# Loading the late weights of an eight-core decoder step in pairs: one transfer, one signal, two neighbouring slots

## The chip, the cores and the metric

The kernel runs on the eight cores of one Trainium2 chip, each core with its own 64 prompt tokens, its own decode sequence and its own copy of the instruction streams. Cores do not talk to each other; all of them read all the weights. The metric is the device time of the slowest core in microseconds (us). An execution is timed as a whole, and one execution is also recorded by the hardware profiler.

## What is computed

One step of a single-layer hybrid decoder, in float32:

```python
u, q, k, v, f, g_ssm, g_att = split(rms_norm(x) @ w_in)
y_ssm = s5_branch(u, ...)            # diagonal state space, then GELU and a gate with w_glu
y_att = forgetting_attention(q, k, v, f)   # prompt: 512 keys; decode: 2048 cached keys + 4 new
merged = sigmoid(g_ssm) * (y_ssm @ w_br_ssm) + sigmoid(g_att) * (y_att @ w_br_att)
x = x + merged @ w_out
xn = rms_norm(x)
x = x + (silu(xn @ w_ffn_gate) * (xn @ w_ffn_up)) @ w_ffn_down
```

Each core holds 68 tokens (64 of the prompt, 4 of its decode sequence), and for keys, values and the state-space input a window of 516 tokens. The model width is 2048, the hidden width of the feed-forward part 5632.

## The kernel before

**Units.** All weights are cut into 464 *units* of 512 KB: 128 partitions by 1024 floats (4 KB a partition). They lie in DRAM one behind the other. Every unit goes through the same four steps. (1) SyncE (SP) issues the transfer into one of 14 raw slots (`load`, line 417, issue at line 420), and its landing is signalled on a semaphore of that slot, `weights_landed0` to `weights_landed13`. (2) ScalarE (ACT) copies it to a rounded high half (`hi_to`, line 436). (3) VectorE (DVE) subtracts to get the low half, written over the raw slot (`lo_to`, line 444). (4) TensorE (PE) multiplies: in `product`, four matmuls of 512 columns with the high half (lines 454, 455) and two with the low half (line 458), and then adds one to `weights_used`. A slot is free for its next unit when `weights_used` has passed the unit that lay in it.

**Order.** All engines take the units in one order, 0 to 463. Units 0 to 87 are the 48 of the wide window products (line 468, 48 matmuls each) with the projection `w_q` and the first 24 gate units between them. From unit 88 (`U_REST`) on come the rest of the gates (40 units, 88 to 127), `w_glu` (8), `w_br_ssm` (16), `w_br_att` (16), `w_out` (32), `w_up` (176, from unit 200; gate and up of the feed-forward part) and `w_down` (88, from unit 376). During units 88 to 151 PE also does the attention: prompt scores, turned probabilities and values (lines 1347, 1355, 1364), and for decoding 16 pages of keys (line 1381) and 16 of values (line 1464), 512 KB each, which GpSimd (POOL) fetches with indirect transfers (line 829) on a DMA queue of its own.

**Rings.** `RAW_SLOTS` and `RAW_PHASES` give the slots in turn, phase by phase. From unit 88 on ten slots go round: 2, 3, 0, 8, 9, 10, 11, 12, 13, 1. Slots 10 to 13 lie over the window's activations, and are free when 87 units are used and `x_own_copied` is 2. Four high-half buffers go round in the same way. So up to ten units are on the way or waiting at a time. ACT and DVE split units as far ahead as the high buffers allow (`ahead`), and their other work (softmax, gates, GELU) stands in the same stream between the splits.

**Queues.** Each engine runs its stream in order, so a wait holds up everything behind it. SP's stream from unit 88 on is nothing but waits and issues of units, and four stores of the output at the end.

Of the kernel before, what the change touches and what calls it, by code (L numbers as in the profile page):

```python
# [15 lines left out]
F32 = mybir.dt.float32  # L16
# [6 lines left out]
P = 128  # L23
# [14 lines left out]
UNIT = 1024  # L38
# [12 lines left out]
UD, UH, UF = KD // KU, KH // KU, KF // KU  # L51
UW = KD // KW
N_WIN, N_GATES, N_GLU, N_BR, N_OUT, N_FFN, N_DOWN = 24, 8, 2, 4, 4, 11, 4
Q_STEPS, G_STEPS = (33, 34, 35, 36, 37), tuple(range(39, 47))
Q_LAST, SMALL = Q_STEPS[-1], 3
G_EARLY = SMALL * len(G_STEPS)
# [21 lines left out]
def u_win(m):  # L78
    return PLACE["win", m]


def small_behind(m):

    end = u_win(m + 1) if m + 1 < N_WIN * UW else len(ORDER)
    return [(*ORDER[u], u) for u in range(u_win(m) + 1, end)]


U_REST = len(ORDER)
U_GLU = U_REST + N_GATES * UD - G_EARLY
U_BRS = U_GLU + N_GLU * UH  # L90
U_BRA = U_BRS + N_BR * UH
U_OUT = U_BRA + N_BR * UH
U_FFN = U_OUT + N_OUT * UD
U_DOWN = U_FFN + N_FFN * 2 * UD
N_UNITS = U_DOWN + N_DOWN * UF


RAW_SLOTS = (0, 1, 2, 3, 4, 5, 6, 7), (0, 1, 2, 3), (1, 2, 3, 0, 8, 9), (2, 3, 0, 8, 9, 10, 11, 12, 13, 1)
HI_SLOTS = (0, 1, 2, 3), (0, 1), (0, 1, 4, 5)
HS_STEP = 24  # L100
XO_STEP = 46
# [32 lines left out]
def slots(phases, starts):  # L134

    slot, before, last = [], [], {}
    for first, end, own in zip((0, *starts), (*starts, N_UNITS), phases):
        for n in range(first, end):
            s = own[(n - first) % len(own)]
            slot.append(s)  # L140
            before.append(last.get(s))
            last[s] = n
    return slot, before
# [13 lines left out]
def page_ring():  # L157

    slot = [i % K_RING for i in range(N_PAGES)] + [i % V_RING for i in range(N_PAGES)]
    before = [max((j for j in range(i) if slot[j] == slot[i]), default=None) for i in range(2 * N_PAGES)]  # L160
    return slot, before, [slot[:i + 1].count(slot[i]) for i in range(2 * N_PAGES)]


def two_pi_parts():
# [12 lines left out]
def build(nc, a):  # L177
# [3 lines left out]
    def at(name, shape, dt, off):  # L181
        n = 4
        for d in shape[1:]:
            n *= d
        assert off + n <= limit, (name, off + n - limit)
        return nc.alloc_sbuf_tensor_at(name, shape, dt, offset=base + off)
# [197 lines left out]
    raw_at = [o_ring + i * SLOT for i in range(ring_r)] + [o_hs + i * SLOT for i in range(4)] \  # L384
        + [o_u, o_u + SLOT] + [o_ring_x + i * SLOT for i in range(4)]
    hi_at = [o_ring + (ring_r + i) * SLOT for i in range(ring_h)] + [o_xo, o_xo + SLOT, o_hi_x, o_hi_x + SLOT]
    w_raw = [at(f"w_raw{i}", [P, UNIT], F32, o) for i, o in enumerate(raw_at)]
    w_lo = [at(f"w_lo{i}", [P, UNIT], F32R, o) for i, o in enumerate(raw_at)]
    w_hi = [at(f"w_hi{i}", [P, UNIT], F32R, o) for i, o in enumerate(hi_at)]
    over_b, in_window = raw_at[8:10], raw_at[10:] + hi_at[4:]  # L390
    raw_slot, raw_before = slots(RAW_SLOTS, RAW_PHASES)
    hi_slot, hi_before = slots(HI_SLOTS, HI_PHASES)
    first_ahead, ahead = units_ahead(hi_before)

    page_slot, page_before, page_times = page_ring()

    ps = nc.alloc_psum_tensor("ps", [P, 8, 512], F32)
# [3 lines left out]
    s_landed = [sem(f"weights_landed{i}") for i in range(len(w_raw))]  # L401
    s_hi, s_lo, s_used = sem("weights_hi"), sem("weights_lo"), sem("weights_used")
    s_bu = sem("bu_summed")
    times_loaded = [raw_slot[:n + 1].count(raw_slot[n]) for n in range(N_UNITS)]

    def slot_free(eng, n, before, offset):

        if before is not None:
            eng.wait_ge(s_used, before + 1)
        elif offset in over_b:  # L410
            eng.wait_ge(s_bu, KH)
        elif offset in in_window:
            eng.wait_ge(s_used, U_REST - 1)
            eng.wait_ge(s_xo, 2)

    def load(sp, n, src):

        s = raw_slot[n]
        slot_free(sp, n, raw_before[n], raw_at[s])
        sp.dma_start(w_raw[s][:, :], src).then_inc(s_landed[s], 16)  # L420

    class Splits:


# [4 lines left out]
    def hi_to(act, last):  # L429

        while hi_done.next <= last:
            n, hi_done.next = hi_done.next, hi_done.next + 1
            s = raw_slot[n]
            act.wait_ge(s_landed[s], 16 * times_loaded[n])
            slot_free(act, n, hi_before[n], hi_at[hi_slot[n]])
            act.activation(w_hi[hi_slot[n]][:, :], w_raw[s][:, :], ACT.Copy).then_inc(s_hi, 1)  # L436

# [179 lines left out]
    with nc.Block() as block:  # L617

        @block.sync
        def _(sp):  # L620

            def load_x(c):
                sp.dma_start(x_raw[:, 4 * c:4 * c + 4, :], a["x_t"][:, 4 * c:4 * c + 4, :]).then_inc(s_x[c], 16)

            sp.dma_start(vecs[:, :], a["vecs"]).then_inc(s_vecs, 16)
            load_x(0)
            sp.dma_start(w_f[:, :, :], a["w_f"]).then_inc(s_in, 16)
            sp.dma_start(sel_f[:, :], a["sel_f"]).then_inc(s_in, 16)
            load(sp, u_win(0), a["w_kvu"][0])
            load_x(1)  # L630
            sp.dma_start(disc[:, 0:3, :], a["ssm"]).then_inc(s_disc, 16)
            load_x(2)
            load(sp, u_win(1), a["w_kvu"][1])
            load_x(3)
            for m in range(2, N_WIN * UW):
                if m == B_STEP:

                    sp.wait_ge(s_ws, W_STEPS // 2)
                    sp.dma_start(b_t[:, :, :, :], a["b_t"]).then_inc(s_disc, 16)
                if m == C_STEP:  # L640

                    sp.wait_ge(s_ws, W_STEPS)
                    sp.dma_start(c_t[:, :, :, :], a["c_t"]).then_inc(s_tab, 16)
                load(sp, u_win(m), a["w_kvu"][m])
                if m == 3:
                    sp.dma_start(ident[:, :], a["ident"]).then_inc(s_tab, 16)
                    sp.dma_start(bf_row[:, :], a["b_f"]).then_inc(s_tab, 16)
                    sp.dma_start(b_state[:, :, :, :], a["b_state"]).then_inc(s_tab, 16)
                for kind, n, u in small_behind(m):
                    load(sp, u, a["w_q" if kind == "q" else "w_gate"][n])  # L650
            for n in range(G_EARLY, N_GATES * UD):
                load(sp, U_REST + n - G_EARLY, a["w_gate"][n])
            for n in range(N_GLU * UH):
                load(sp, U_GLU + n, a["w_glu"][n])
            for n in range(N_BR * UH):
                load(sp, U_BRS + n, a["w_br_ssm"][n])
            for n in range(N_BR * UH):
                load(sp, U_BRA + n, a["w_br_att"][n])
            for n in range(N_OUT * UD):
                load(sp, U_OUT + n, a["w_out"][n])  # L660
            for n in range(N_FFN * 2 * UD):
                load(sp, U_FFN + n, a["w_up"][n])
            for n in range(N_DOWN * UF):
                load(sp, U_DOWN + n, a["w_down"][n])
            for t in range(N_DOWN):
                sp.wait_ge(s_y, t + 1)
                sp.dma_start(a["y_out"][:, t * NT:(t + 1) * NT], y_out[:, t * NT:(t + 1) * NT]).then_inc(s_yout, 16)

            sp.wait_ge(s_yout, 16 * N_DOWN)
            sp.wait_ge(s_out, 16 * 3)  # L670
            for e in range(2):
                sp.wait_ge(s_vout[e], 16 * HEADS // 2)
# [181 lines left out]
        def _(act):  # L854
# [17 lines left out]

            window_hi(0)
            hi_to(act, u_win(0))
            window_hi(1)
            squares(0)
            window_hi(2)
            hi_to(act, u_win(1))
            window_hi(3)
            squares(1)  # L880
            hi_to(act, u_win(2))
            squares(2)
            hi_to(act, first_ahead)
# [1333 lines left out]
```

## Time and profile before

| | us |
|---|---|
| median of 3 runs (lowest to highest) | 1109.03 (1107.33 to 1114.68) |
| the profiled execution | 1106.32 |
| its span, slowest core (core 1) | 1104.5 |
| spans of the eight cores | 1095.9 to 1104.5 |
| PE busy | 1028.7 (93%) |
| DVE busy | 839.0 (76%) |
| ACT busy | 606.4 (55%) |
| granted TensorE clock, all cores (mean) | 0.980 to 0.985 |

A unit that waits in a slot costs nothing; what matters is which engine or transfer the end of a stage waits for. The share of the 16 DMA engines is given by stretch. Where it is 1.00, transfers stand in line; where it is lower, they have pauses.

### The profile page before, as it was taken

What the parts mean: (1) busy time and instruction counts of PE and PEld (TensorE: products, weight loads), DVE (VectorE), ACT (ScalarE), POOL (GpSimd) and SP (SyncE); (2) the same over time, 40 slices, a digit from 0 to 9 for tenths busy, and PEclk for the clock granted to TensorE, in tenths of its full rate; (3) what the DMA queues carried; (4) which work ended last, traced back from release to release, by engine and by line L of the source; (5) the groups of instructions that cost most, each with busy time, mean ns of one, the idle gap of its engine ahead of it and who ended that gap; (6) DMA issues with size and microseconds to landing.
All of it is one profiled execution on the core that took longest, in us unless ns stands there. A gap on an engine that the chain in (4) does not pass through costs nothing.

```text
span 1104.5 us, 15949 instructions; the slowest of 8 cores (1095.9 to 1104.5 us)
## 1 busy us (share of the span) xinstructions
PE 1028.7 (93%) x6196; PEld 698.6 (63%) x6196; DVE 839.0 (76%) x1073; ACT 606.4 (55%) x737; POOL 241.6 (22%) x374
## 2 busy tenths in 40 slices
PE   5999999999989897799888998999999999999998
PEld 4799999999877676455554554544444444444444
DVE  5987778645998699565655998888778778877876
ACT  5513344233443334454774776877767666766665
POOL 2584440566200795122220000000000000000000
PEclk9999999999999998899989999999999999999999
DMA  9422140223655456998999999999999999999996
GB/s 273 136 76 77 58 134 20 78 77 119 208 192 174 163 201 158 320 309 286 298 296 329 310 333 329 325 335 325 332 333 327 334 327 327 327 332 331 333 323 232
DMA packets 75451, 270.63 MB, mean 245 GB/s; under 512 B 10140, under 2 KB 10308, under 8 KB 74540
## 3 DMA queue, kind: packets, MB, share of 16 engines
q1 hardware_dynamic: 68976, 251.12, 69.6%
q0 software_dynamic: 5248, 18.22, 5.4%
q8 instruction: 49, 0.80, 0.3%
q10 hardware_dynamic: 1152, 0.28, 0.1%
q14 instruction: 26, 0.21, 0.1%
HBM read 268.40 MB, written 1.18 MB: 244 GB/s over the span
## 4 chain that ended last, share of the span: by engine, by line
PE 44%; DMA 31%; DVE 16%; ACT 5%; issue 3%; SPq 1%; POOL 0%; DVEq 0%; POOLq 0%; ACTq 0%
PE ps L468 19%; DMA w_raw<-w_up 15%; DMA w_raw<-w_down 8%; DVE w_lo L444 8%; PE ps L458 7%; PE ps L454 6%; PE ps L455 5%; ACT w_hi L436 4%; DMA w_raw<-w_gate 3%; DMA x_raw<-x_t 2%; DMA page<-cache_v,idx 1%; PE ps L1195 1%; DMA w_raw<-w_out 1%; PE ps L1364 1%; PE ps L1209 1%
## 5 line engine op out<-in xcount | busy, mean ns | idle before, releaser
L444 DVE TENSOR_TENSOR w_lo<-w_raw,w_hi 128x1024 fp32r<-128x1024 f32 x464 | 572.1, 1244 | 223.8 <-ACT w_hi L436 217.7
L436 ACT ACTIVATE w_hi<-w_raw 128x1024 fp32r<-128x1024 f32 x464 | 489.3, 1059 | 446.8 <-PE ps L468 143.2
L468 PE MATMUL ps<-xn_hi,w_hi 128*128 128x258 f32 x768 | 163.1, 294 | 2.0 <-DVE stage L1752 1.9
L468 PE MATMUL ps<-xn_lo,w_hi 128*128 128x258 f32 x768 | 158.1, 288 | 0.1
L454 PE MATMUL ps<-w_hi,x_hi 128*68 128x512 f32 x352 | 140.3, 399 | 4.1 <-ACT w_hi L436 3.5
L455 PE MATMUL ps<-w_hi,x_lo 128*68 128x512 f32 x352 | 138.5, 394 | 0.0
L468 PEld LDWEIGHTS ps<-xn_hi,w_hi 128*128 128x128 f32 x768 | 123.3, 195 | 6.5 <-DVE stage L1752 2.5
L468 PEld LDWEIGHTS ps<-xn_lo,w_hi 128*128 128x128 f32 x768 | 121.9, 194 | 0.6 <-DVE xn_lo L1666 0.3
L458 PE MATMUL ps<-w_lo,x_hi 128*68 128x512 f32 x352 | 115.8, 410 | 6.2 <-DVE w_lo L444 1.9
L468 PE MATMUL ps<-xn_hi,w_lo 128*128 128x258 f32 x768 | 102.5, 287 | 5.1 <-DVE w_lo L444 5.1
L468 PEld LDWEIGHTS ps<-xn_hi,w_lo 128*128 128x128 f32 x768 | 97.7, 192 | 5.9 <-DVE w_lo L444 5.5
L458 PEld LDWEIGHTS ps<-w_lo,x_hi 128*68 128x68 f32 x352 | 39.2, 138 | 66.4 <-DVE w_lo L444 58.4
L454 PEld LDWEIGHTS ps<-w_hi,x_hi 128*68 128x68 f32 x352 | 48.5, 138 | 48.0 <-ACT w_hi L436 17.2
L454 PE MATMUL ps<-w_hi,h_hi 128*68 128x512 f32 x176 | 70.2, 399 | 2.1 <-ACT w_hi L436 1.7
L455 PE MATMUL ps<-w_hi,h_lo 128*68 128x512 f32 x176 | 69.1, 393 | 0.0
L455 PEld LDWEIGHTS ps<-w_hi,x_lo 128*68 128x68 f32 x352 | 48.7, 138 | 27.2
L458 PE MATMUL ps<-w_lo,h_hi 128*68 128x512 f32 x176 | 57.9, 410 | 3.0
L454 PEld LDWEIGHTS ps<-w_hi,h_hi 128*68 128x68 f32 x176 | 24.2, 138 | 26.8 <-ACT w_hi L436 9.5
L458 PEld LDWEIGHTS ps<-w_lo,h_hi 128*68 128x68 f32 x176 | 19.6, 137 | 33.2 <-DVE w_lo L444 29.8
L454 PE MATMUL ps<-w_hi,xn_hi 128*68 128x512 f32 x80 | 31.9, 399 | 4.8 <-DVE c_row L1886 4.8
L454 PE MATMUL ps<-w_hi,xo_hi 128*68 128x512 f32 x80 | 34.6, 433 | 0.0
L829 POOL DMA_INDIRECT page<-cache_k,idx x16 | 20.2, 1261 | 58.8 <-PE ps L1381 57.7
(405 smaller groups left out, 1315.5 us busy)
## 6 DMA issues: line engine op xcount, KB each, us to landing
w_raw<-w_up SPq DMA_DIRECT2D x176, 512.0 KB, 12.7
w_raw<-w_down SPq DMA_DIRECT2D x88, 512.0 KB, 12.8
w_raw<-w_gate SPq DMA_DIRECT2D x64, 512.0 KB, 6.9
w_raw<-w_kvu SPq DMA_DIRECT2D x48, 512.0 KB, 4.2
w_raw<-w_out SPq DMA_DIRECT2D x32, 512.0 KB, 9.1
w_raw<-w_q SPq DMA_DIRECT2D x16, 512.0 KB, 4.9
w_raw<-w_br_ssm SPq DMA_DIRECT2D x16, 512.0 KB, 10.1
w_raw<-w_br_att SPq DMA_DIRECT2D x16, 512.0 KB, 6.7
```

The costliest lines, as they stand in the source:

```text
L436: act.activation(w_hi[hi_slot[n]][:, :], w_raw[s][:, :], ACT.Copy).then_inc(s_hi, 1)
L444: eng.tensor_tensor(w_lo[s][:, :], w_raw[s][:, :], w_hi[hi_slot[n]][:, :].bitcast(F32), ALU.subtract)\
L454: pe.matmul(out, hi(KU * j + kt), whi[:, cols], start=j == 0 and kt == 0, stop=False)
L455: pe.matmul(out, lo(KU * j + kt), whi[:, cols], start=False, stop=False)
L458: mm = pe.matmul(out, hi(KU * j + kt), wlo[:, kt * NT:(kt + 1) * NT], start=False, stop=j == units - 1 and kt == KU - 1)
L468: mm = pe.matmul(ps[:, bank + half, 0:HT], w[:, kt * P:(kt + 1) * P], x[:, s * KW + kt, half * HT:(half + 1) * HT], start=first, stop=last ...
L829: pool.indirect_dma_start(page[page_slot[i]][:, :], None, a["cache_k" if i < N_PAGES else "cache_v"], bass.IndirectOffsetOnAxis(ap=idx[:, ...
L1195: mm = pe.matmul(ps[:, 5, m * 16 * BLOCKS:(m + 1) * 16 * BLOCKS], pw_nat[:, w % 2, s, g, :, :].rearrange("p c n -> p (c n)"), u_nat[:, w / ...
L1209: mm = pe.matmul(ps[:, 4 + c, 0:4 * OWN], b_t[:, t, c, :], uz[:, t, :, :].rearrange("p j n -> p (j n)"), start=True, stop=True)
L1364: mm = pe.matmul(ps[:, 7, h * OWN_P:(h + 1) * OWN_P], v_nat[:, h // 4, b, h % 4 * P:(h % 4 + 1) * P], prob_t[:, b, 64 * e:64 * e + 64], st ...
```

## The change

From unit 88 on SP issues one transfer for two units, 2n and 2n + 1, into two slots that lie side by side (1 MB, 128 partitions by 2 by 1024 floats), with one signal on the first slot's semaphore. It waits until both slots are free. ACT waits for that one signal before it splits either unit. The slot tables are put in pairs: 2 and 3, 8 and 9, 0 and 1, 10 and 11, 12 and 13. The work of ACT, DVE, PE and POOL and its order stay as they are.

```diff
-RAW_SLOTS = (0, 1, 2, 3, 4, 5, 6, 7), (0, 1, 2, 3), (1, 2, 3, 0, 8, 9), (2, 3, 0, 8, 9, 10, 11, 12, 13, 1)
+RAW_SLOTS = (0, 1, 2, 3, 4, 5, 6, 7), (0, 1, 2, 3), (1, 2, 3, 8, 9, 0), (2, 3, 8, 9, 0, 1, 10, 11, 12, 13)
...
+def loads(slot):
+
+    of = [slot[n] if n < U_REST else slot[n - n % 2] for n in range(N_UNITS)]
+    count, seen = [], {}
+    for n in range(N_UNITS):
+        if n < U_REST or n % 2 == 0:
+            seen[of[n]] = seen.get(of[n], 0) + 1
+        count.append(seen[of[n]])
+    return of, count
...
-    w_raw = [at(f"w_raw{i}", [P, UNIT], F32, o) for i, o in enumerate(raw_at)]
+    w_two = [at(f"w_two{i}", [P, 2, UNIT], F32, raw_at[i]) for i in range(0, len(raw_at), 2)]
+    w_raw = [w_two[i // 2][:, i % 2, :] for i in range(len(raw_at))]
...
-    times_loaded = [raw_slot[:n + 1].count(raw_slot[n]) for n in range(N_UNITS)]
+    landed_on, times_loaded = loads(raw_slot)
...
+    def load_two(sp, n, src):
+
+        s = raw_slot[n]
+        slot_free(sp, n, raw_before[n], raw_at[s])
+        slot_free(sp, n + 1, raw_before[n + 1], raw_at[s + 1])
+        sp.dma_start(w_two[s // 2][:, :, :], src.rearrange("a p n -> p a n")).then_inc(s_landed[s], 16)
...
-            act.wait_ge(s_landed[s], 16 * times_loaded[n])
+            act.wait_ge(s_landed[landed_on[n]], 16 * times_loaded[n])
...
-            for n in range(G_EARLY, N_GATES * UD):
-                load(sp, U_REST + n - G_EARLY, a["w_gate"][n])
+            for n in range(G_EARLY, N_GATES * UD, 2):
+                load_two(sp, U_REST + n - G_EARLY, a["w_gate"][n:n + 2])
...
-            for n in range(N_DOWN * UF):
-                load(sp, U_DOWN + n, a["w_down"][n])
+            for n in range(0, N_DOWN * UF, 2):
+                load_two(sp, U_DOWN + n, a["w_down"][n:n + 2])
```

The same is done to the loops over `w_glu`, `w_br_ssm`, `w_br_att`, `w_out` and `w_up`.

SP's stream at unit 88, before: units 88 to 97. The number behind `w_raw` is the slot, `x_own_copied` marks the four that need the window's space, and each waits for the one unit that lay in its slot.

```order
L420 DMA w_raw2_179<-w_gate 128x1024 [waits weights_used]
L420 DMA w_raw3_180<-w_gate 128x1024 [waits weights_used]
L420 DMA w_raw0_177<-w_gate 128x1024 [waits weights_used]
L420 DMA w_raw8_185<-w_gate 128x1024 [waits weights_used]
L420 DMA w_raw9_186<-w_gate 128x1024 [waits weights_used]
L420 DMA w_raw10_187<-w_gate 128x1024 [waits x_own_copied,weights_used]
L420 DMA w_raw11_188<-w_gate 128x1024 [waits x_own_copied,weights_used]
L420 DMA w_raw12_189<-w_gate 128x1024 [waits x_own_copied,weights_used]
L420 DMA w_raw13_190<-w_gate 128x1024 [waits x_own_copied,weights_used]
L420 DMA w_raw1_178<-w_gate 128x1024 [waits weights_used]
```

The same ten units in the changed kernel:

```order
L439 DMA w_two2_178<-w_gate 128x2x1024 [waits weights_used]
L439 DMA w_two8_181<-w_gate 128x2x1024 [waits weights_used]
L439 DMA w_two0_177<-w_gate 128x2x1024 [waits weights_used]
L439 DMA w_two10_182<-w_gate 128x2x1024 [waits weights_used,x_own_copied]
L439 DMA w_two12_183<-w_gate 128x2x1024 [waits weights_used,x_own_copied]
```

Slot 1, which unit 87 held, was loaded last of the ten and is now in the third transfer. By the tables the five transfers wait for the use of units 83, 85, 87, 86 and 86; before, the ten waited for 82, 83, 84, 85, 86, four times 86, and 87. As SP goes in order, the window's four slots now come behind the use of unit 87.

ACT's stream a little later, before: the splits of units 99 to 103.

```order
L436 ACTIVATE w_hi5_210<-w_raw3_180 128x1024 [waits weights_used,weights_landed3]
L436 ACTIVATE w_hi0_205<-w_raw0_177 128x1024 [waits weights_used,weights_landed0]
L436 ACTIVATE w_hi1_206<-w_raw8_185 128x1024 [waits weights_used,weights_landed8]
L436 ACTIVATE w_hi4_209<-w_raw9_186 128x1024 [waits weights_used,weights_landed9]
L436 ACTIVATE w_hi5_210<-w_raw10_187 128x1024 [waits weights_used,weights_landed10]
```

The same splits in the changed kernel:

```order
L455 ACTIVATE w_hi5_203<-w_two2_178 128x1024 [waits weights_used,weights_landed2]
L455 ACTIVATE w_hi0_198<-w_two8_181 128x1024 [waits weights_used,weights_landed8]
L455 ACTIVATE w_hi1_199<-w_two8_181 128x1024 [waits weights_used,weights_landed8]
L455 ACTIVATE w_hi4_202<-w_two0_177 128x1024 [waits weights_used,weights_landed0]
L455 ACTIVATE w_hi5_203<-w_two0_177 128x1024 [waits weights_used,weights_landed0]
```

The order of the splits is unchanged; two neighbours now wait for the same signal.

## Rows read from the trace of the kernel before

**Rows 1.** The page: DMA share and GB/s in 40 equal slices of the span

```profile
DMA  9422140223655456998999999999999999999996
GB/s 273 136 76 77 58 134 20 78 77 119 208 192 174 163 201 158 320 309 286 298 296 329 310 333 329 325 335 325 332 333 327 334 327 327 327 332 331 333 323 232
```

**Rows 2.** Busy time by stretch, core 1 (stretch, length, engines, clock, DMA share, GB/s)

```profile
431.80:435.30 3.50, 3.50 (x31) 3.50 (x30) 2.32 (x4) 0.00 (x0) 0.75 (x2) 1.00 0.55 59
...
470.00:570.00 100.00, 89.72 (x746) 52.19 (x746) 64.22 (x85) 63.75 (x79) 21.27 (x20) 0.94 0.95 295
570.00:600.00 30.00, 25.60 (x255) 13.41 (x258) 15.53 (x17) 13.12 (x13) 6.46 (x7) 0.97 1.00 329
...
665.00:946.00 281.00, 269.37 (x1106) 136.68 (x1105) 225.81 (x209) 198.69 (x208) 0.00 (x0) 1.00 1.00 330
```

**Rows 3.** Who waited for whom, 665 to 1100 us (total us, times, longest)

```profile
ACT w_hi L436 <- DMA w_raw<-w_up: 73.8, 138, 1.4
ACT w_hi L436 <- DMA w_raw<-w_down: 43.7, 83, 1.3
...
ACT w_hi L436 <- PE ps L458: 6.9, 14, 0.8
```

**Rows 4.** The issues of `w_up`: ns of one, first and last start; us to landing

```profile
L420 SPq DMA_DIRECT2D w_raw<-w_up x176: 327/328/328, 665.4 to 945.0; - x176
...
w_raw<-w_up SPq DMA_DIRECT2D x176, 512.0 KB, 12.7
```

**Rows 5.** Stretches near the end: core 1, then its neighbour, core 0

```profile
1091.00:1094.00 3.00, 2.90 (x12) 1.30 (x11) 2.45 (x2) 2.21 (x3) 0.00 (x0) 1.00 0.88 354
...
1090.00:1097.00 7.00, 6.95 (x31) 4.21 (x32) 6.06 (x5) 4.25 (x4) 0.00 (x0) 1.00 0.27 108
```

**Rows 6.** The chain of waits around unit 88 (start us, us, what)

```profile
427.97 7.30 PE ps L468 x48
...
440.33 20.68 DMA w_raw<-w_gate
461.03 1.06 ACT w_hi L436
462.12 1.23 DVE w_lo L444
...
464.00 3.67 PE ps L1364 x16
```

**Rows 7.** SP's issues from the first window slot on: core 1, then core 0

```profile
431.79 7.04 SPq L420 DMA_DIRECT2D w_raw<-w_gate  x7
...
437.75 12.48 SPq L420 DMA_DIRECT2D w_raw<-w_gate  x10
```

**Rows 8.** ACT's splits of units 100 (core 0) and 101 (core 1)

```profile
460.88 1.05 ACT L436 ACTIVATE w_hi<-w_raw 128x1024 fp32r<-128x1024 f32 x1
...
463.56 1.06 ACT L436 ACTIVATE w_hi<-w_raw 128x1024 fp32r<-128x1024 f32 x1 [1.47 <-DMA w_raw<-w_gate]
```

**Rows 9.** Transfers of units issued in 470:543, 580:600 and 100:248, us to landing

```profile
L420 SPq DMA_DIRECT2D w_raw<-w_gate x19: 327/328/328, 470.3 to 519.2; - x19
...
DMA to landing us min/median/max: 5.1/7.8/9.1
...
DMA to landing us min/median/max: 8.4/12.7/15.2
...
DMA to landing us min/median/max: 3.2/3.4/9.0
```

**Rows 10.** ACT's splits of two successive units in the pages of values

```profile
578.38 1.06 ACT L436 ACTIVATE w_hi<-w_raw 128x1024 fp32r<-128x1024 f32 x1 [1.06 <-PE ps L458]
580.49 1.06 ACT L436 ACTIVATE w_hi<-w_raw 128x1024 fp32r<-128x1024 f32 x1 [1.05 <-PE ps L458]
```

**Rows 11.** The last units, core 1

```profile
1094.30 5.02 DVE L444 TENSOR_TENSOR w_lo<-w_raw,w_hi 128x1024 fp32r<-128x1024 f32 x4 [0.43 <-ACT w_hi L436]
...
1097.00 1.06 ACT L436 ACTIVATE w_hi<-w_raw 128x1024 fp32r<-128x1024 f32 x1 [0.20 <-DMA w_raw<-w_down]
...
1098.39 0.63 PE L458 MATMUL ps<-w_lo,h_hi 128*68 128x512 f32 x2
1098.86 0.39 PE L454 MATMUL ps<-w_hi,h_hi 128*68 128x512 f32 x1
...
1099.78 0.63 PE L458 MATMUL ps<-w_lo,h_hi 128*68 128x512 f32 x2
```

**Rows 12.** A transfer of 1 MB in the light part of the kernel

```profile
b_t<-b_t SPq DMA_DIRECT2D x1, 1024.0 KB, 4.7
```

More of the change, by code:

```diff
@@ L650, in _ @@
                     load(sp, u, a["w_q" if kind == "q" else "w_gate"][n])
-            for n in range(G_EARLY, N_GATES * UD):
-                load(sp, U_REST + n - G_EARLY, a["w_gate"][n])
[L653 to L662, printed above, removed]
-            for n in range(N_DOWN * UF):
-                load(sp, U_DOWN + n, a["w_down"][n])
+            for n in range(G_EARLY, N_GATES * UD, 2):
+                load_two(sp, U_REST + n - G_EARLY, a["w_gate"][n:n + 2])
+            for n in range(0, N_GLU * UH, 2):
+                load_two(sp, U_GLU + n, a["w_glu"][n:n + 2])
+            for n in range(0, N_BR * UH, 2):
+                load_two(sp, U_BRS + n, a["w_br_ssm"][n:n + 2])
+            for n in range(0, N_BR * UH, 2):
+                load_two(sp, U_BRA + n, a["w_br_att"][n:n + 2])
+            for n in range(0, N_OUT * UD, 2):
+                load_two(sp, U_OUT + n, a["w_out"][n:n + 2])
+            for n in range(0, N_FFN * 2 * UD, 2):
+                load_two(sp, U_FFN + n, a["w_up"][n:n + 2])
+            for n in range(0, N_DOWN * UF, 2):
+                load_two(sp, U_DOWN + n, a["w_down"][n:n + 2])
             for t in range(N_DOWN):
```

## The prediction

> **What bounds the kernel now.** I read the page's slices first. From the slice at 442 us on, the DMA engines are busy nine tenths or more and move some 300 to 335 GB/s [rows 1]. Units 88 to 463 all load in this part. Then the stretches: 0.95 of DMA time in 470:570, 1.00 in 570:600, 1.00 at 330 GB/s in 665:946 [rows 2]. The waits agree: from 665 us ACT waits for landings 221 times, 117.5 us in all, against 6.9 us for PE [rows 3]. A unit takes 279.6 / 175 = 1.60 us there [rows 4], and PE needs 1.39 (one low half to the next, 1098.39 to 1099.78) [rows 11]. So two thirds of the units run at the pace of the memory. Who sets that pace shows at the end: when core 0 moved only 108 GB/s, core 1 moved 354 in 0.88 of the time, which is 402 while busy [rows 5]. Its engines can do 402 and get 330 while the neighbour loads too. A saving in the number of transfers does not touch that.
>
> Two places are not of this kind. Around unit 88 the chain goes through PE's last window product (427.97 to 435.27) and then through one landing, that of unit 100: 20.68 us in flight, then ACT at 461.03, DVE, and PE's values at 464.00 [rows 6]. From there to about 570 PE sets the pace, with DMA at 0.95.
>
> **The change part by part.**
>
> *Issues.* 376 issues of 0.328 us become 188, on an SP that waits for slots between them. SP is on no chain; 0 us. That holds as long as an issue is shorter than 1.6 us.
>
> *The pace of the memory.* Same bytes, same 4 KB rows in DRAM, half as many transfers and signals. The nearest row is the 1.00 of 665:946 [rows 2]: the engines have no pause in which a larger transfer could save. I take 0. From below: one megabyte landed in 4.7 us where traffic was light, two units one after the other need 2 x 3.2 [rows 9, 12], so a pair could save 1.7 us of somebody's time; with 12.7 / 1.6 = 8 units in flight an eighth of it, 0.21 us, could be the engines', 188 x 0.21 = 40 us. From above, two read streams half a megabyte apart may share the memory worse; the slices of that part spread from 323 to 335 GB/s [rows 1], 1% either way of the mean, or 4 us on 420.
>
> *Slots come free in pairs.* The first unit of a pair is issued when PE has used one more unit, and it lands with its partner. Take the ring: ten slots, so ten of PE's steps from one use of a slot to the next.
> In 665:946 that is 10 x 1.60 = 16 us. A pair needs 4.7 to land when nothing is ahead of it, then two splits of ACT (2.1), DVE's second (1.2), PE's last product (1.4): 9.4 us. 6.6 us remain in which the transfers can stand in line, so the DMA does not run dry. 0 us.
> In 470:543 SP issues 19 gate units in 48.9 us [rows 9], 2.7 us a unit, so the ring takes 27. In flight 7.8 [rows 9] plus a partner (2.7), then 4.7 of splits and product, and the head start of up to three units that ACT has (8.1): 23.3. Covered by 3.7 us; 0 us, and this is the thin place (below).
>
> *The start at unit 88.* SP issued four window slots from 431.79 on [rows 7] and had unit 92 in flight. Now the third pair, units 92 and 93, waits for PE's last window product (435.27 [rows 6]), and the window slots queue behind it on SP: 3.5 us later. What the DMA did in this time is the price: in 431.80:435.30 it moved 59 GB/s, 0.2 MB [rows 2], that is 0.4 unit, and unit 92 before it: 1.4 units x 1.6 = 2.2 us at most. At least 0: core 0 began the same batch at 437.75, 6 us after core 1 [rows 7], and split unit 100 at 460.88 against 461.03 [rows 6, 8]. In core 0 the pages may have been later too, so I take the middle, **+1.1**.
>
> *Unit 100 waits for unit 101.* They now share a signal. On core 1 unit 101 was split at 463.56 on landing [rows 8], 2.5 us after 100. ACT is held on its first wait, the DVE step and the turned probabilities behind it with it, so PE's values move from 464.0 to 466.5: **+2.5**. From then on PE sets the pace, and with ten full slots nobody can catch up. From about 570 the DMA does, also without pauses to catch up in. The shift lasts to the end. At least 0, if PE turns out to be held by something else at 464; at most 3.2, two transfers' time, if a page goes between the two.
>
> *The end.* Units 462 and 463 land together at 1097.00 [rows 11]. Then ACT 1.07, DVE 1.24, PE's low half of 462 (0.47), all of 463 (1.39): 1101.2. Now PE ends at 1099.78 + 0.47 = 1100.25. **+1.0**; between 0.5, if the last pair lands earlier as its neighbour idles, and 1.5.
>
> *Slots 8 and 9 four units earlier (units 36 to 38).* Unit 36 waits for the summed inputs instead of unit 32, a step of PE right behind it, with three products in hand: 0.
>
> Sum: 1.1 + 2.5 + 1.0 = 4.6 us. Against the profiled execution, 1106.3 + 4.6 = 1110.9; this one lies 2.7 below the median, so 1109.0 + 4.6 = **1113.6, say 1114**.
>
> **A rule against the sum.** The rows have the memory's pace unmoved by the size of a transfer. The Trainium skill, "DMA: Bandwidth & Descriptors", Rules for kernel authors, asks for at least 1 MiB per DMA for full bandwidth, and under Bandwidth it measures 341 GB/s at that size on one core alone. By its fit of 2.0 us plus bytes over 436 GB/s a unit costs 3.2 us and a pair 4.4; the trace has 3.2 and 4.7, so the fit agrees on a single transfer, and an estimate by it would give 2.0 us a pair back if transfers ran one by one. No row shows them one by one here.
>
> **The rivals.**
>
> *A: larger transfers move faster.* A pair saves time of the engines, and the pace of 1.60 falls towards PE's 1.39. For it: 402 GB/s are possible [rows 5], and 6.4 against 4.7 us. Against it: the 402 came with an idle neighbour, with the same half-megabyte transfers. If a third of the 40 us came, 13 us: 1114 - 13 = 1101. The skill's rule above is this rival. 10%.
>
> *B (slower): the ring gets too short among the pages of values.* In 570:600 ACT takes a unit each 2.1 us [rows 10], the ring is 21 us. In flight 12.7 [rows 9], plus the partner with a page between them (2 x 1.6 = 3.2), two splits (2.3) and two products with their pages (4.2): 22.4. With the longest landing, 15.2, it is 24.9. Above 21 PE waits for each pair: (24.9 - 21) / 10 x 32 units (128 to 159) = 12.5 us. Against it: DMA is at 1.00 in this stretch, so a late PE loses nothing while the line is not empty. It decides where the DMA share falls below the 0.95 to 1.00 of now. Time: 1109 + 4.6 + 12.5 = 1126. 17%.
>
> *C: nothing shows.* Unit 100 is not what held PE, core 0's case holds for the start, and the end is within a run's noise: 1109 to 1110. 18%.
>
> **How the numbers follow.** My case 55%, C 18%, B 17%, A 10%. What a measurement of this kernel can tell from no change is about 1%, 11 us: below 1098 is faster, above 1120 slower. Case A gives 1101, and more of it (up to 40 us) goes below 1098: faster 7%. Case B is above 1120 nearly always: 16%, and my case and C hardly: slower 17%. The rest, 76%, is within 1%. The range: below, C with the memory 1% better and the lowest run (1109 - 4 - 2) = 1103; above, B's 1126. Most of A's stronger forms and B's worse ones stay outside, under 2 in 10.
>
> **What would show it.** The pace: `w_up` units at 1.60 us, GB/s 330 and DMA 1.00 from 665 us on; 1.55 or less speaks for A. Landing of a pair: about 11 to 12 us after its issue. ACT's first split after unit 99 at 463 to 466 us instead of 461.03, and then all stages 3 to 4 us later with no step between. DMA share of 470:570 and 570:600 as now; 0.90 or less, and ACT waiting for landings there, is B. Last landing to last low half: 4.2 us instead of 3.3. The prediction is wrong if the pace moves, or if the shift at unit 100 is gone by 600 us.

## The result: 0.55% slower, and the profile after

| us | before | after |
|---|---|---|
| median (lowest to highest), 14 runs each on one chip | 1110.28 (1107.33 to 1151.46) | 1116.03 (1113.61 to 1117.12) |
| the profiled execution | 1106.32 | 1113.71 |
| its span, slowest core | 1104.5 | 1111.9 (core 5) |

In some executions the cores of one die show a lower granted clock and the time is some per cent longer; the ratios, and the means over executions further below, leave those out. The ratio is 1.0055 [1.0043, 1.0066], 6.1 us. It lies within the 1% that the prediction counts as no change, though its interval does not reach 1.

The page of the changed kernel, DMA share and GB/s in 40 slices:

```profile
DMA  8422130224554555998989999999999999999995
GB/s 265 139 77 77 58 134 20 77 77 133 193 189 171 169 175 140 322 321 290 302 278 334 325 331 330 327 334 322 331 324 334 323 332 326 332 330 326 333 324 209
```

Against [rows 1] the slices from 665 us on read nearly the same; the lowest slice after 442 us is 278 (556 to 584 us, where the pages of values begin) instead of 286 (497 to 525 us, in the pages of keys), with two slices of 8 in the DMA row where one stood. By stretch, the slowest core (stretch, length, busy time of PE, PEld, DVE, ACT, POOL, clock, DMA share, GB/s):

```profile
470.00:570.00 100.00, 91.22 (x713) 53.78 (x713) 64.15 (x84) 60.77 (x69) 19.06 (x17) 0.93 0.92 297
570.00:600.00 30.00, 26.65 (x291) 14.55 (x294) 15.67 (x18) 14.83 (x23) 8.68 (x9) 0.94 1.01 322
665.00:946.00 281.00, 267.02 (x1096) 138.20 (x1094) 218.34 (x206) 188.91 (x207) 0.00 (x0) 1.00 1.00 328
```

The share of 470:570 fell from 0.95 (core 1) to 0.92 (core 5), as a mean over the eight cores from 0.97 to 0.94; 328 GB/s stand where [rows 2] have 330. The page's issues of `w_up` (KB each, us to landing):

```profile
w_two<-w_up SPq DMA_DIRECT2D x88, 1024.0 KB, 11.3
```

Who waited for whom, 665 to 1100 us (us in total, times, longest):

```profile
ACT w_hi L455 <- DMA w_two<-w_up: 88.5, 78, 2.3
ACT w_hi L455 <- DMA w_two<-w_down: 49.8, 42, 2.3
```

ACT waits about half as often as in [rows 3], each time a little over twice as long, 138.3 us instead of 117.5: it still runs at the pace of the memory. The largest difference arises at the start. The chain of waits around unit 88 (start us, us, what), core 5, and behind it SP's first six issues and ACT's splits of units 100 and 101 in order of time:

```profile
423.47 10.01 DMA w_two<-w_gate
...
445.84 21.36 DMA w_two<-w_gate
...
467.29 1.06 ACT w_hi L455
```

```profile
423.47 19.52 SPq L439 DMA_DIRECT2D w_two<-w_gate  x6
...
467.29 2.00 ACT L455 ACTIVATE w_hi<-w_two 128x1024 fp32r<-128x1024 f32 x2 [2.90 <-DMA w_two<-w_gate]
```

In [rows 6] the transfer of unit 100 was issued at 440.33, took 20.68 us, and its split began at 461.03. Here the pair 100 and 101 is issued at 445.84, takes 21.36, and the split begins at 467.29. It is tempting to take the 5.5 us between the two issues as a late issue, but [rows 6] are core 1 and these rows are core 5, and the cores of one execution are that far apart. Core 5 of the kernel before, its issue of unit 100 and its split:

```profile
445.95 0.33 SPq L420 DMA_DIRECT2D w_raw<-w_gate  x1
...
461.76 1.06 ACT L436 ACTIVATE w_hi<-w_raw 128x1024 fp32r<-128x1024 f32 x1 [0.43 <-DMA w_raw<-w_gate]
```

So core 5 issued unit 100 at the same time in both kernels and split it 5.5 us later. Means over the eight cores of the two profiles are better evidence (us, before and then after): unit 88 is issued at 412.3 and 423.4, unit 92 at 430.9 and 436.6, unit 100 at 442.6 and 444.2; the split of unit 99 begins at 456.7 and 460.3, of 100 at 460.0 and 465.8, of 101 at 462.6 and 466.8. The first transfers leave much later, the queue behind them is late by then, and unit 100 waits 1.6 us more than its neighbour 101 on top. The shift of the mean is 3.7 us at unit 131, 5.1 at 199, 6.1 at 463 and 6.3 at the end.

The last landing and PE's last low half, core 5:

```profile
1102.54 2.01 ACT L455 ACTIVATE w_hi<-w_two 128x1024 fp32r<-128x1024 f32 x2 [0.46 <-DMA w_two<-w_down]
...
1107.17 0.63 PE L477 MATMUL ps<-w_lo,h_hi 128*68 128x512 f32 x2
```

From landing to low half 4.6 us, against 2.8 in [rows 11] (1097.00 to 1099.78). Three pairs landed here in 5 us and DVE had six subtractions in a row. Over the cores whose last landing is recorded, from the last landing to the end of the span is 7.8 to 8.1 us (means of each profile, all runs below included) where the last two units are waited for separately and 9.0 to 9.6 where one wait is for both: 1.4 us more.

### The profile page after: what moved, and what is told of

Same layout as the page of the kernel before. It is cut to its first block, busy times and chain, and to the rows that moved or that the text cites. A ratio compares the mean times of both kernels' runs of the same rounds, so it can differ in the third digit from the quotient of the medians.

```text
span 1111.9 us, 15947 instructions; the slowest of 8 cores (1100.6 to 1111.9 us)
## 1 busy us (share of the span) xinstructions
PE 1025.6 (92%) x6196; PEld 701.6 (63%) x6196; DVE 827.8 (74%) x1073; ACT 591.0 (53%) x737; POOL 243.7 (22%) x374
## 2 busy tenths in 40 slices
DMA packets 72443, 270.61 MB, mean 243 GB/s; under 512 B 7132, under 2 KB 7300, under 8 KB 71532
## 4 chain that ended last, share of the span: by engine, by line
PE 43%; DMA 32%; DVE 16%; ACT 5%; issue 3%; SPq 1%; DVEq 0%; ACTq 0%
PE ps L487 18%; DMA w_two<-w_up 15%; DVE w_lo L463 9%; DMA w_two<-w_down 8%; PE ps L477 7%; PE ps L473 6%; PE ps L474 5%; DMA w_two<-w_gate 4%; ACT w_hi L455 4%; DMA w_two<-w_out 2%; DMA x_raw<-x_t 2%; DMA w_two<-w_br_att 1%; PE ps L1214 1%; PE ps L1383 1%; PE ps L1228 1%
## 5 line engine op out<-in xcount | busy, mean ns | idle before, releaser
L463 DVE TENSOR_TENSOR w_lo<-w_two,w_hi 128x1024 fp32r<-128x1024 f32 x464 | 560.4, 1241 | 242.0 <-ACT w_hi L455 233.3
L455 ACT ACTIVATE w_hi<-w_two 128x1024 fp32r<-128x1024 f32 x464 | 473.7, 1054 | 466.9 <-PE ps L487 136.5
L477 PEld LDWEIGHTS ps<-w_lo,x_hi 128*68 128x68 f32 x352 | 42.9, 138 | 58.6 <-DVE w_lo L463 39.5
L474 PEld LDWEIGHTS ps<-w_hi,h_lo 128*68 128x68 f32 x176 | 24.3, 138 | 13.9
## 6 DMA issues: line engine op xcount, KB each, us to landing
w_two<-w_br_ssm SPq DMA_DIRECT2D x8, 1024.0 KB, 12.5
```

The costliest lines, as they stand in the source:

```text
L463: eng.tensor_tensor(w_lo[s][:, :], w_raw[s][:, :], w_hi[hi_slot[n]][:, :].bitcast(F32), ALU.subtract)\
L474: pe.matmul(out, lo(KU * j + kt), whi[:, cols], start=False, stop=False)
L477: mm = pe.matmul(out, hi(KU * j + kt), wlo[:, kt * NT:(kt + 1) * NT], start=False, stop=j == units - 1 and kt == KU - 1)
```

## The experiments

They ran on three other chips: `e_order`, `e_signals`, `e_early` and `e_late` on one, `e_from98` on another, all others on the third. The kernel before takes 1098 to 1100 us on each, and each kernel has five rounds against it on its own chip. The ratio is too coarse to part steps of 2 us, so a second measure is read from every profile: when ACT starts the split of a unit, as the mean over the eight cores, minus the same of the kernel before run again (`r_before`, one execution on the third of these chips). I take odd units, since the first unit of a pair waits for the second by nature. Cores of one kernel differ by 2.5 to 6 us (one standard deviation), so a mean is good to about 2 us, and all share the one execution of the kernel before. Even the same kernel differs between chips: the profile of the kernel before on the first chip, held against `r_before`, reads +2.0 at unit 131, +3.6 at 199 and +7.0 at the end. The last column is therefore a third measure, without a profile: the span as the mean over the cores and over all executions that the ratio counts, minus the same of the kernel before run beside it on the same chip, with its 95% interval. The profile of `r_before` has a mean span that is 2.7 us longer than the kernel before takes by this measure on the chip of `e_order`, 2.6 longer than on that of `e_from98` and 0.6 longer than on its own. So the profile columns of the four on the first of these chips, and of `e_from98`, read too small by about 2 us at the end, and by an unknown part of it earlier.

| kernel | ratio | unit 131 | 145 | 199 | 463 | end | end, all executions |
|---|---|---|---|---|---|---|---|
| `r_before` | 1.0014 [0.9981, 1.0048] | 0 | 0 | 0 | 0 | 0 | +0.5 ± 1.1 |
| `r_after` | 1.0047 [1.0017, 1.0077] | +5.5 | +5.1 | +7.9 | +7.6 | +8.0 | +7.1 ± 1.2 |
| `e_order`: new slots, single | 1.0030 [1.0018, 1.0043] | +2.4 | +2.1 | +2.1 | +0.5 | +0.4 | +2.3 ± 0.8 |
| `e_signals`: wait for two, then single | 1.0059 [1.0042, 1.0075] | +5.0 | +4.6 | +5.3 | +3.6 | +3.8 | +6.1 ± 1.0 |
| `e_joint`: single, ACT waits for two | 1.0034 [1.0000, 1.0069] | +3.2 | +2.5 | +3.4 | +2.1 | +2.5 | +4.2 ± 1.0 |
| `e_start`: pairs in 88 to 127 | 1.0035 [1.0010, 1.0060] | +6.0 | +6.0 | +5.3 | +4.5 | +4.6 | +4.6 ± 1.1 |
| `e_early`: pairs in 88 to 199 | 1.0087 [1.0067, 1.0108] | +5.6 | +4.8 | +7.2 | +4.9 | +5.1 | +7.9 ± 1.6 |
| `e_late`: pairs from 200 | 1.0023 [1.0006, 1.0040] | +0.4 | -0.3 | -0.5 | -2.9 | -2.4 | +0.8 ± 1.1 |
| `e_window`: window's slots first | 1.0068 [1.0034, 1.0102] | +7.7 | +7.3 | +9.8 | +7.3 | +7.8 | +6.3 ± 1.1 |
| `e_from98`: pairs from 98 | 1.0061 [1.0037, 1.0085] | +2.5 | +2.0 | +4.3 | +1.6 | +1.9 | +4.9 ± 1.0 |
| `e_rows`: rows of 8 KB | 0.9988 [0.9958, 1.0018] | +4.0 | +3.9 | +8.5 | -2.2 | -1.7 | -0.6 ± 0.9 |
| `e_best`: 8 KB from 200, single ahead | **0.9933 [0.9910, 0.9957]** | +1.3 | +0.7 | +1.2 | -8.0 | -7.6 | -7.0 ± 1.0 |

The two kernels themselves, run again as controls:

> The kernel before again, for a trace on the chip of the experiments, and as a measure of what a ratio of two equal kernels is: 1.000. Two ratios of this size that differ by less than it shows are one value.

> The changed kernel again, on the chip of the experiments. Pairs for units 88 to 199 alone had 1.0087 and pairs from unit 200 alone 1.0023. If the two add up, this is 1.011. If the first measurement holds on every chip, 1.0055, and then pairs in the feed-forward part give something back once there are pairs ahead of them.

Measured: 1.0014 and 1.0047. The kernel before differs from itself by 0.14%, so 0.1 or 0.2% says nothing here. The changed kernel lies nearer to the 1.0055 of the first chip than to the sum of its two parts, 1.011; by the last column the parts add up to 7.9 + 0.8 = 8.7 against 7.1, the same within the intervals.

**Which part of the change costs at the start?** Each experiment has a predicate that says which units go in pairs; for the others the two transfers are issued one by one. For `e_order` it is never true:

```diff
+def paired(n):
+    return False
...
+        if not paired(n):
+            load(sp, n, src[0])
+            load(sp, n + 1, src[1])
+            return
```

> All transfers are single units with their own signals as before; only the changed slot order stays, by which the window's four slots come behind slot 1, that is behind the use of unit 87. My sum has the late start at 1.1 us (0 to 2.2): ratio to before 1.001, 1.000 to 1.002. If the whole shift at unit 100 came from the late start, it would be 1.003 and ACT's split of unit 100 would be 4 us later. If the slots' order does nothing: 1.000.

In the next, SP waits for both slots as the change does, but then issues two transfers with a signal each:

```diff
+        if not paired(n):
+            slot_free(sp, n, raw_before[n], raw_at[s])
+            slot_free(sp, n + 1, raw_before[n + 1], raw_at[s + 1])
+            for i in range(2):
+                sp.dma_start(w_raw[s + i][:, :], src[i]).then_inc(s_landed[s + i], 16)
+            return
```

> SP waits for both slots of a pair, then issues two single transfers with a signal each. The late start and the late freeing of slots stay, the shared landing goes. My theory: the shared signal costs 2.5 us at unit 100 and 1.0 at the end, so 3.5 of the 6 us go: ratio 1.001 to 1.003. Rival, that slots coming free in pairs is what costs: as the change, 1.0055.

Measured: the new order alone 1.0030 and +2.4 us at unit 131; with the wait for both slots 1.0059 and +5.0 us, nearly the +5.5 of the whole change. Both miss what was expected: the order costs more than the 1.001 (2.3 us at the end over all executions), and the second gives the rival's number, not 1.001 to 1.003. The issue times agree (means over the cores, `e_order` and then `e_signals`, same chip): unit 88 at 411.8 and 424.3, unit 92 at 430.4 and 437.4. Stretches of core 1, the kernel before run again, then `e_order`, then `e_signals` (columns as above):

```profile
407.00:442.00 35.00, 28.67 (x171) 22.33 (x170) 33.59 (x33) 13.80 (x14) 21.13 (x15) 0.95 0.59 169
470.00:570.00 100.00, 89.71 (x743) 51.75 (x742) 63.38 (x86) 63.49 (x80) 21.96 (x20) 0.93 0.96 312
```

```profile
407.00:442.00 35.00, 28.82 (x172) 22.49 (x172) 33.58 (x32) 12.86 (x13) 21.11 (x15) 0.95 0.53 147
```

```profile
407.00:442.00 35.00, 27.75 (x157) 22.13 (x156) 32.37 (x32) 11.90 (x12) 21.71 (x17) 0.90 0.49 150
470.00:570.00 100.00, 89.71 (x745) 52.05 (x733) 64.87 (x87) 63.98 (x80) 21.01 (x20) 0.95 0.94 310
```

Over all cores the mean of 407:442 is 176, 160 and 142 GB/s (147 in the change): 35 us x 34 GB/s = 1.2 MB, 2.3 units of the memory's time, 3.6 us, are not moved there with the wait for two. (`r_before` is the highest of the single kernels; on the first chip the means are 169 and 143, 26 GB/s.) In 442:470 the DMA engines are full (0.99 or 1.00 in all), so it isn't made up there, and in 470:570 kernels with the late issue have a lower share (0.91 to 0.94), not a higher one.

**Does the shared signal cost by itself?** Here the transfers stay single and early (the window's slots in front of 0 and 1), and ACT waits for both landings.

```diff
-            act.wait_ge(s_landed[landed_on[n]], 16 * times_loaded[n])
+            for k in (n, n + 1 - 2 * (n % 2)) if n >= U_REST else (n,):
+                act.wait_ge(s_landed[landed_on[k]], 16 * times_loaded[k])
```

> Single transfers, each issued as soon as its own slot is free, window slots ahead of slots 0 and 1; but ACT waits for both landings of a pair before it splits either. The shared signal alone, without late issue. Prediction's steps: 2.5 at unit 100 and 1.0 at the end, ratio 1.003. What the experiments now say: at unit 100 to 145 at most 1 us, some 2 to 3 us more between units 146 and 200, 1.2 at the end: 1.003 to 1.0045, with ACT's split of unit 130 within 1 us of before. If the shared signal is free: 1.000.

Measured: 1.0034, +3.2 us at unit 131, where the same order with separate signals has +0.4 (`e_late`, which is single up to unit 199) and +1.3 (`e_best`, likewise). So the shared wait costs 1.9 to 2.8 us when the issue is early. That is the size of the prediction's step, and not the at most 1 us at unit 130 that was expected just before the run. ACT's splits of core 1, in `e_joint` and then in `e_signals`:

```profile
458.83 2.00 ACT L465 ACTIVATE w_hi<-w_two 128x1024 fp32r<-128x1024 f32 x2 [0.83 <-issue]
465.61 2.01 ACT L465 ACTIVATE w_hi<-w_two 128x1024 fp32r<-128x1024 f32 x2 [2.78 <-issue]
```

```profile
462.75 1.06 ACT L466 ACTIVATE w_hi<-w_two 128x1024 fp32r<-128x1024 f32 x1 [0.17 <-DMA w_two<-w_gate]
466.28 1.06 ACT L466 ACTIVATE w_hi<-w_two 128x1024 fp32r<-128x1024 f32 x1 [2.47 <-DMA w_two<-w_gate]
467.71 1.06 ACT L466 ACTIVATE w_hi<-w_two 128x1024 fp32r<-128x1024 f32 x1 [0.38 <-DMA w_two<-w_gate]
```

Two splits run together after one wait in the first, and each has its own in the second. The two costs do not add: late issue alone 5.0, shared signal alone 3.2, both 5.5. At the end, over all executions and with the 1.4 of the tail taken off where the last landing is shared: 6.1, 2.8 and 5.7.

**Where do the pairs cost?** The same edit with other bounds in the predicate (88 to 127; 88 to 199; from 200, with the window's slots in front):

> Pairs only for the rest of the gates, units 88 to 127; all later transfers single. Theory: the late issue at the start costs 5 us at unit 130, and with single transfers after it nothing is added and nothing comes back: ratio 1.0045. Rival: the cost lies in the later stages with pages of values and w_out, then 1.001 to 1.002.

> Pairs only for units 88 to 199, single units for w_up and w_down. My theory: the start and unit 100, 3.6 to 4.6 us, stay to the end, ratio 1.0035 to 1.0045; the last landing to the end as before. If the feed-forward part were able to catch up, 1.000 to 1.002.

> Pairs only from unit 200 on (w_up and w_down); before that single units, and the window's slots ahead of slots 0 and 1. My theory: only the end costs, +1.0 us, ratio 1.001, and a w_up unit takes 1.60 us as before. If larger transfers changed the pace of the memory by 0.5 percent either way, this would be -2 or +2 us more: 0.999 or 1.003.

Measured: all kernels with pairs from unit 88 on are 4.0 to 7.7 us late at unit 131, those that are single there 0.4 to 2.4. Pairs from unit 200 on alone give 1.0023, hardly more than the kernel before against itself, and +0.8 us at the end, no more than the tail. Pairs up to 199 alone give 1.0087, twice what was expected and more than the whole change (1.0055 and 1.0047). The last column shows that this is no gain of the late pairs: +7.9 ± 1.6 against +7.1 ± 1.2. The ratios part because the kernel before beside `r_after` had 5 of 29 executions with two or four cores at a granted clock of about 0.96 (1104.8 to 1109.9 us); beside `e_early` it had none.

A second place shows in the columns 145 and 199. Kernels with joined transfers and late issue also in units 128 to 199 lose 2.3 to 2.8 us more there (`r_after`, `e_early`, `e_window`, `e_from98`; `e_rows` 4.6). The six others change by -0.7 to +0.9, among them `e_signals`, with the same waits for two slots but a signal each. It takes both, then. In the first chip's two profiles the shift grows by 1.6 in this place, and the last column has 4.6 for pairs up to 127 and 7.9 for pairs up to 199. ACT's waits for `w_out` in 600:665, core 1, in the kernel before run again and then in `r_after`:

```profile
ACT w_hi L436 <- DMA w_raw<-w_out: 5.5, 12, 1.0
```

```profile
ACT w_hi L455 <- DMA w_two<-w_out: 9.9, 10, 2.0
ACT w_hi L455 <- PE ps L477: 8.3, 14, 2.2
ACT w_hi L455 <- DMA w_two<-w_br_ssm: 3.9, 1, 3.9
```

The waits are there, but the mean DMA share of this stretch is 0.99 before and 0.98 after, 0.65 us. That is not the whole of 2.8. In `r_after` 0.6 of it is there at unit 165 and 2.4 at 185, so most arises among the 32 units of `w_out` (168 to 199); in `e_rows` all 4.6 is there at unit 155. Which wait starts it stays open.

**Can the slot order mend it?** With pairs, the window's slots ahead of slots 0 and 1:

```diff
-RAW_SLOTS = ... (2, 3, 8, 9, 0, 1, 10, 11, 12, 13)
+RAW_SLOTS = ... (2, 3, 8, 9, 10, 11, 12, 13, 0, 1)
```

> The change with the window's four slots ahead of slots 0 and 1, so that they no longer wait for the use of unit 87. With single transfers the order cost 3.3 us (1.003). If the queue behind unit 87 is what costs, this is 3.3 us faster than the changed kernel. If the pairs' late issue covers it, within 1 us of it.

and, with the same order, units 88 to 97 single and pairs from unit 98 (`return n >= U_REST + 10`):

> As the window's slots first, with pairs, but units 88 to 97 are brought as single transfers again and pairs begin at unit 98. If the lateness of the change arises in the first ten units, where the slots come free one by one while the queue is dry, ScalarE's split of unit 130 starts at most 2 us later than in the kernel before, and the time is 1.001 to 1.003 of it. If it arises from the slots that come free in pairs in all of the stretch up to about 470 us, the split of unit 130 starts 3 to 5 us later and the time is 1.005 or more. The tail costs about 1 us in either case, as with all pairs at the end.

Measured: the order alone mends nothing with pairs (1.0068). In its profile two cores ran at a clock of 0.96 instead of 0.98; the other six are late by 6.2 us at unit 130, in `r_after` by 5.9. With ten single units first, the shift at 131 falls to 2.5, so by the profiles half of the start's cost or more comes from these ten. It is 1.3 at unit 99, 3.8 at 100 and 2.7 at 101: the first shared landing shows as the prediction had it. But the ratio, 1.0061, is no better than the change's. The profile's +1.9 at the end is one of those that read too small; against the kernel before on its own chip it is +4.9 ± 1.0, where all pairs have 6.3 and 7.1. So ten single units save 1 to 2 us at the end, each difference good to 1.5, and pairs behind them cost about 3.5 besides the tail, at the first shared landing and in units 146 to 199. Of the two cases written down before the run neither holds alone: the later one has the time, the first nearly the shift.

**Is it the size of a transfer or the length of its rows?** So far a transfer of 1 MB has the same rows of 4 KB as two of 512 KB. Here two units lie interleaved in DRAM, so that each partition of a pair is one row of 8 KB. The host only lays the weights out; the 24 gate units ahead of unit 88 are read out of the same layout one by one.

```diff
+    for name in ("w_gate", "w_glu", "w_br_ssm", "w_br_att", "w_out", "w_up", "w_down"):
+        shared[name] = np.ascontiguousarray(shared[name].reshape(-1, 2, P, UNIT).transpose(0, 2, 1, 3))
...
-        sp.dma_start(w_two[s // 2][:, :, :], src.rearrange("a p n -> p a n")).then_inc(s_landed[s], 16)
+        sp.dma_start(w_two[s // 2][:, :, :], src).then_inc(s_landed[s], 16)
```

> The change with the two units of a pair interleaved in DRAM, partition by partition, so that each partition reads one row of 8 KB instead of two of 4 KB half a megabyte apart. My theory: the memory is shared by two cores and its pace does not depend on the rows, as the changed kernel. Rival: longer rows move faster, then a unit in the feed-forward part takes under 1.57 us, and the whole is 5 us or more faster than the changed kernel.

and only `w_up` and `w_down` in this form, everything before unit 200 single, the window's slots in front:

> Single transfers up to unit 199, window slots ahead of slots 0 and 1, and from unit 200 on pairs that are interleaved in DRAM, rows of 8 KB. In the run with such rows from unit 88 on the feed-forward part moved 340 GB/s against 331: 264 units x 1.585 x 9/340 = 11 us less, and 1.2 more at the end: 10 us faster than before, ratio 0.991. If the gain there was only the making up of a lost start, 1.000.

The packets on the page of the kernel before run again, of the changed kernel on the first chip, and of `e_rows`:

```profile
DMA packets 75451, 270.63 MB, mean 247 GB/s; under 512 B 10140, under 2 KB 10308, under 8 KB 74540
```

```profile
DMA packets 72443, 270.61 MB, mean 243 GB/s; under 512 B 7132, under 2 KB 7300, under 8 KB 71532
```

```profile
DMA packets 48379, 270.61 MB, mean 247 GB/s; under 512 B 7132, under 2 KB 7300, under 8 KB 23404
```

The change took away only 75451 - 72443 = 3008 packets, all under 512 B: sixteen for each of 188 transfers less. The rows remained. With 8 KB they are halved. What that does, in 700:900: the kernel before run again, `r_after`, `e_rows` (all core 1), the last with its row of 600:665:

```profile
700.00:900.00 200.00, 193.57 (x801) 100.72 (x800) 161.20 (x144) 139.37 (x143) 0.00 (x0) 1.00 1.01 330
```

```profile
700.00:900.00 200.00, 193.58 (x795) 100.35 (x796) 157.54 (x144) 134.60 (x143) 0.00 (x0) 1.00 1.00 331
```

```profile
600.00:665.00 65.00, 63.24 (x312) 37.24 (x304) 57.47 (x62) 44.07 (x50) 0.00 (x0) 1.00 0.91 315
700.00:900.00 200.00, 195.12 (x822) 105.84 (x821) 162.22 (x148) 138.52 (x148) 0.00 (x0) 1.00 1.00 341
```

Means over the cores: 331, 333 and 340 GB/s. From unit 201 to 463 `e_rows` gains 8.7 + 2.2 = 10.9 us on the profile of `r_before` and `e_best` 9.4. Kernels with pairs of 4 KB rows there gain 0.4 to 2.9, and single ones 0.8 to 2.4, the same within the error; against the mean of those nine, 1.9, the longer rows give 8 to 9 us. The rival written down for `e_rows` is what came, not my theory: 1.54 us a unit, and 7.7 us less than the changed kernel at the end. In `e_rows` the gain is spent before: at the joined units up to 199 the queue has gaps, 0.89 at 298 GB/s in 570:618 and 0.93 at 316 in 600:665 as means, so the whole is 0.9988. `e_best` leaves that part single, and its page reads:

```profile
GB/s 279 134 78 78 59 117 39 79 59 79 217 229 122 136 232 125 296 336 331 316 283 336 314 349 329 336 339 342 340 336 344 342 334 344 341 339 340 338 346 222
...
w_two<-w_up SPq DMA_DIRECT2D x88, 1024.0 KB, 10.9
```

0.9933 [0.9910, 0.9957]: 1092.97 us where the kernel before takes 1099.69, 7.0 us less at the end over all executions, where 10 were expected. It beats both kernels. Rows of 8 KB in transfers of one unit were not tried, so that the longer rows would do it without the larger transfers is not shown.

## Why the prediction was right in its total, and where its steps were not

*The total* was 4.6 us above before; measured 6.1 (ratio) on the first chip, 0.47% or 5.2 us when run again on another (`r_after`), and 7.1 ± 1.2 as the mean span there. 1116 lies in the range. That it came so near is in good part luck, as the steps show.

*The start at unit 88* is the step that failed. It was priced at 1.1, at most 2.2, from the bytes moved in 3.5 us [rows 2]. Measured: late issue with its own signals, order included, is 5.0 us at unit 131 (4.6 against `e_late` on the same chip) and 6.1 ± 1.0 at the end. Two things went wrong. The bound counted one wait, of the third pair behind PE's last window product, and that alone, with the order of the slots, costs 2.4 (`e_order`). But every pair of the ring waits for one unit more while the queue is short: the first pair leaves 12.5 us later than its first unit did, the third 7.0 (`e_signals` against `e_order`). And core 0 of [rows 7, 8], 6 us later to issue with the same split time, was read as a sign that lateness is absorbed. It is one core of one execution; the eight-core means say no.

*Unit 100 waits for unit 101*, 2.5, had its mechanism and nearly its size when alone (1.9 to 2.8). In the change it adds only 0.5 to the late issue (5.5 against 5.0), less than these means can part. Summing the two terms was wrong. That they overlap because ACT goes through one wait for both is my reading; what is measured is that they do not add.

*No catching up* held. The shift of unit 131 is there at the end, with ten slots or full DMA engines behind it.

*Slots 8 and 9 four units earlier* at 0 held: at unit 87 all profiles with the changed table on the three chips are within 0.7 us of `r_before`.

*Slots in pairs*: 0 held from 665 us on (share 1.00, same pace). The place called thin, 470:570, has 0.93 instead of 0.96 as a mean, but `e_signals` and `e_start` have it as well (0.93 and 0.94) and no further shift arises there. In units 146 to 199, for which I had worked out a shortage only as rival B, 1.6 (first chip) to 2.8 us more are lost, against B's 12.5 us. The mechanism is of B's kind; its size and exact place are not.

*The memory's pace* at 0 was right for the reason given: same bytes and same rows in engines without a pause. The 40 us from below were not there. The share of units at this pace was misread: 264 of 464 are loaded from 665 us on, nearer to three fifths than two thirds; no term used it. *The end*, 1.0 within 0.5 to 1.5, measured 1.4.

*Rival A* fell as it stood: a transfer of twice the size moved 333 GB/s against 331. The Trainium skill, "DMA: Bandwidth & Descriptors", Rules for kernel authors, asks for at least 1 MiB per DMA; with a full queue behind every transfer the size alone bought nothing here. The fit that the prediction took from the same page of the Trainium skill is stated there for transfers issued by GpSimd, while all these are issued by SP. What moved the pace was the larger transfer with longer rows: 340 GB/s.

So errors of opposite kinds met: one term too small by some 4 us, one counted in full that overlapped (2 us), and one left out (2 to 3 us). Corrected so, the sum is 8 to 10 us, while the mean of shifts, 8.0 at the end of `r_after`, is itself 2 us uncertain. In the profiles of the first chip the shift at unit 131 is 3.7, by chance the 3.6 of the two wrong terms together.

## What to carry to other kernels

Where a stream of transfers is bound by the memory, count packets and the bytes in each, not transfers: joining two units halves the number of transfers and signals, and changes nothing that the DMA engines spend time on. A transfer that needs two slots starts when the second is free. Here that cost time at the head of the stream, where the queue is short, and in the stages up to unit 199, and it was not made up behind full engines; from unit 200 on it cost only the tail. So keep single units until the line is long. Compare means over cores, on one chip: two cores of one execution were as far apart as the effect that was looked for. When one signal and one wait are both later, look for which one the chain goes through before adding them.

## What was unexpected of the hardware

With all eight cores loading, rows of 4 KB moved 331 GB/s per core at a share of 1.00, in transfers of either size (331 and 333), and 1 MB transfers with rows of 8 KB 340, 2.6% more, though the engines were shown as busy in both. [rows 5] had 402 while busy, beside a neighbour that moved 108 GB/s. So a share of 1.00 is not a fixed rate: it was 331, 340 or 402 GB/s, by the rows and by what the neighbour did.
